# Hybrid decoder layer on eight cores: the first activations of the output stage in three loads, and the last unit's head pairs earlier

### What does this kernel compute?

```python
# D_MODEL 1024, SEQ 2048, BATCH 16; 8 MLA heads, 4 GLA heads (key 64, value 128)
h = rmsnorm(x, norm_in_g)
cq, ckv, kr, gate_mla, gq, gk, gv, gk_low, gate_gla, merge_a, merge_b = split_in(h @ w_in)
...
o_mla = mla_attention(q_nope, q_rope, k_nope, k_rope, v_mla)       # causal softmax
y_a = (o_mla * silu(gate_mla)) @ w_mla_br
...
o_gla = rmsnorm(gla_chunked(qg, kg, vg, log_a), gla_norm_g)        # recurrent over chunks
y_b = (o_gla * silu(gate_gla)) @ w_gla_br
merged = sigmoid(merge_a) * y_a + sigmoid(merge_b) * y_b
x = x + merged @ w_out
e = rmsnorm(p @ w_ple, ple_norm_g)
x = x + sigmoid(rmsnorm(x, ple_gate_norm_g) @ w_ple_gate) * e
return rmsnorm(x, final_norm_g)
```

### Which lines change?

- The transfer of `hu_first` slices 0 to 7 is issued once head pair 29 is done, ahead of the last unit's `ua` store; slices 12 to 15 follow behind that store's issue, and slices 8 to 11 once the store has landed. The first gate product waits for the first piece alone, the first branch product for the other two (signal `G_u0_in`).
- ScalarE does pairs 28 and 29 at the start of the last unit's first step, 30 at that step's end and 31 at the start of the second step. GpSimd does 28, 29 and 30 after step 24 and 31 after step 25.
- The last unit's windows change: the third step has K1, G0, G1, the fourth G2, G3. (The three programs run `todo[:1]`, `todo[1:-1]` and `todo[-1:]`; ScalarE `todo[:-1]` and `todo[-1:]`.)
- VectorE's `finish(31)` moves behind the products of m = 4 of stage P.

```diff
             def window(u, t):
-                return [w for w in WINDOWS[t] if u < 7 or w[0] != "M"] if u < 8 else []
+                if u == 7 and t > 1:
+                    return [[("K", 1), ("G", 0), ("G", 1)], [("G", 2), ("G", 3)]][t - 2]
+                return WINDOWS[t] if u < 8 else []
...
-                hu0_in = signal("G_hu0_in")
+                hu0_in, u0_in = signal("G_hu0_in"), signal("G_u0_in")
...                                                    # sync (SP)
                     for u in range(8):
                         if u >= 2:
                             store(u - 2)
+                        if u == 7:
+                            sp.wait_ge(*ua_done.at(29))
+                            sp.dma_start(out=hu_first[:, 0:8, :], in_=hu[0, :, 0:8, :]).then_inc(*hu0_in.mark(0, by=16))
                         sp.wait_ge(*ua_done.at(4 * u + 3))
                         sp.dma_start(out=hu[ORDER[u], :, 8:12, :], in_=ua).then_inc(*ua_out.mark(u, by=16))
...
-                    sp.dma_start(out=hu_first[:, 0:8, :], in_=hu[0, :, 0:8, :]).then_inc(*hu0_in.mark(0, by=16))
+                    sp.wait_ge(*u_out[0].at(0))
+                    sp.dma_start(out=hu_first[:, 12:16, :], in_=hu[0, :, 12:16, :]).then_inc(*u0_in.mark(0, by=16))
                     sp.wait_ge(*ua_out.at(7))
-                    sp.wait_ge(*u_out[0].at(0))
-                    sp.dma_start(out=hu_first[:, 8:16, :], in_=hu[0, :, 8:16, :]).then_inc(*hu0_in.mark(1, by=16))
+                    sp.dma_start(out=hu_first[:, 8:12, :], in_=hu[0, :, 8:12, :]).then_inc(*u0_in.mark(1, by=16))
...                                                    # gpsimd, step n = 4 * u + t
-                        if u < 7 and t < 2:
+                        if u < 6 and t < 2:
                             pair(4 * (u + 1) + 2 * t)
                             pair(4 * (u + 1) + 2 * t + 1)
+                        elif n == 24:
+                            pair(28)
+                            pair(29)
+                            pair(30)
+                        elif n == 25:
+                            pair(31)
...                                                    # scalar, ahead of the step's work
-                            if u < 8 and t in (1, 2):
+                            if u == 7 and t == 0:
+                                pair(28)
+                                pair(29)
+                            elif u == 7 and t == 1:
+                                pair(31)
+                            elif u < 7 and t in (1, 2):
                                 pair(4 * u + 2 * t - 1)
...                                                    # scalar, behind it
-                            if u < 8 and t < 2:
+                            if u < 7 and t < 2:
                                 pair(4 * u + 2 * t)
+                            if (u, t) == (7, 0):
+                                pair(30)
...                                                    # vector, end of stage G
                     finish(30)
-                    finish(31)
+                    return finish
...                                                    # tensor, early_merge
+                    if (m, w) == (0, 0):
+                        last(pe, "G_u0_in")
                     if (m, w) == (0, 1):
                         last(pe, "G_wgl_in")
                     merge_branch(pe, 0, m, w, 2)
...                                                    # vector, stage P
                     for m in range(EARLY, 8):
                         products(0, m)
+                        if m == EARLY:
+                            finish(31)
```

More of the change, by code:

```diff
@@ L1721, in scalar, with vector @@
                     drain(act, "P")
-                def vector(dve):
+                def vector(dve, finish):
                     def products(g, m):
@@ L1837, in _ @@
                 mla[4](dve)
-                gla[4](dve, opening[3])
-                out_[4](dve)
+                out_[4](dve, gla[4](dve, opening[3]))
     return nc, ({n: sg_.values for n, sg_ in signals.items()}, {n: sg_.total for n, sg_ in signals.items()})
```

### What does the profiler show before the change?

How to read it: one execution, slowest core, us unless ns; L and a number is a source line. 1 busy time by engine, 2 the same in 40 slices (tenths; PEclk the granted TensorE clock), 3 DMA queues, 4 the chain that set the end, 5 groups by cost and what they waited for, 6 DMA issues and landing times.

```text
span 1439.1 us, 24459 instructions; the slowest of 8 cores (1431.2 to 1439.1 us)
## 1 busy us (share of the span) xinstructions
PE 1301.6 (90%) x6768; PEld 601.2 (42%) x6768; DVE 719.5 (50%) x950; ACT 771.0 (54%) x1167; POOL 458.6 (32%) x609
## 2 busy tenths in 40 slices
PE   3758889897899999999999699999999999999993
PEld 1324444444344444444444244444444444444441
DVE  4656454436444113655556344555555555555565
ACT  2547577776578986666666223333333333333343
POOL 2322122113203003455554233333333333333341
PEclk9989999999899999999999899999999999999997
DMA  8577558626324916678884526353534353534511
GB/s 206 156 185 163 148 113 181 154 89 158 84 83 113 160 61 161 132 159 204 175 184 104 115 85 184 77 137 75 133 80 137 77 139 81 140 81 81 126 47 61
DMA packets 123007, 180.84 MB, mean 126 GB/s; under 512 B 71663, under 2 KB 84352, under 8 KB 119680
## 3 DMA queue, kind: packets, MB, share of 16 engines
q1 hardware_dynamic: 103824, 138.32, 37.8%
q0 software_dynamic: 19056, 40.98, 14.5%
HBM read 124.15 MB, written 53.08 MB: 123 GB/s over the span
## 4 chain that ended last, share of the span: by engine, by line
PE 70%; issue 7%; ACT 7%; DVE 5%; DMA 4%; POOL 4%; SPq 1%; DVEq 0%; ACTq 0%; POOLq 0%
PE ps L1366 15%; PE ps L1506 8%; PE ps L418 7%; PE ps L1480 7%; PE ps L1373 7%; PE ps L437 7%; PE ps L329 5%; PE ps L876 3%; PE ps L893 3%; PE ps L1497 2%; ACT pT L647 2%; PE ps L375 1%; DMA hu<-hu 1%; DMA hTG<-x 1%; POOL hu L1042 1%
## 5 line engine op out<-in xcount | busy, mean ns | idle before, releaser
L647 ACT ACTIVATE pT<-ps 128x1024 bf16<-128x1024 f32 (+1 forms) x320 | 277.6, 894 | 114.7 <-PE ps L421 53.0
L418 PE MATMUL ps<-qT,kT 96*128 96x512 bf16 (+3 forms) x640 | 181.2, 352 | 18.7 <-ACT pT L647 11.5
L437 PE MATMUL ps<-pT,V 128*128 128x512 bf16 (+3 forms) x640 | 167.1, 350 | 2.9 <-DVE oc L739 2.8
L1366 PE MATMUL ps<-hu,wP 128*128 128x512 bf16 x512 | 122.5, 382 | 12.0 <-DMA hu<-hu 9.8
L1366 PE MATMUL ps<-wreg,wP 128*128 128x512 bf16 x512 | 120.9, 379 | 0.8 <-DVE t L1401 0.4
L1506 PE MATMUL ps<-wpg,x1nT 128*128 128x512 bf16 x512 | 117.4, 383 | 4.0 <-ACT x1nT L1677 4.0
L893 PE MATMUL ps<-hTG,wreg 128*128 128x512 bf16 x520 | 117.3, 379 | 1.4 <-ACT vs L1115 1.4
L1394 ACT ACTIVATE sa<-ps 128x512 bf16<-128x512 f32 x112 | 66.3, 592 | 96.2 <-DVE t L1401 52.1
L418 PEld LDWEIGHTS ps<-qT,kT 96*128 96x128 bf16 x640 | 62.7, 98 | 99.5 <-issue 60.1
L1609 POOL TENSOR_TENSOR stP<-stP,powc 128x1 f32<-128x1 f32 x64 | 32.8, 512 | 210.9 <-ACT junkP L1691 205.6
L1754 DVE TENSOR_TENSOR et<-et,sig 128x1024 f32<-128x1024 f32 x32 | 39.2, 1225 | 114.8 <-ACT sig L1684 114.7
(11 more groups left out here) (208 smaller groups left out, 2385.1 us busy)
## 6 DMA issues: line engine op xcount, KB each, us to landing
raw<-oc POOLq DMA_DIRECT2D x32, 512.0 KB, 4.5
xtP<-x SPq DMA_DIRECT2D x28, 512.0 KB, 5.3
out<-xtP SPq DMA_DIRECT2D x28, 512.0 KB, 4.0
xt<-x SPq DMA_DIRECT2D x26, 512.0 KB, 5.2
hTG<-hu SPq DMA_DIRECT2D x8, 1024.0 KB, 14.9
wreg<-hu SPq DMA_DIRECT2D x4, 2048.0 KB, 12.9
hu<-hu SPq DMA_DIRECT2D x3, 2048.0 KB, 13.3
hu<-hT SPq DMA_DIRECT2D x4, 1024.0 KB, 8.4
```

Source lines behind the costliest of these rows:

```text
L418: ins = pe.matmul(ps[o][:, c0:512], lhsT=kT[0:96, 2 * i + hh, T * 128:(T + 1) * 128], rhs=qT[b % 2][0:96, 2 * i + hh, c0:512], start=True, ...
L437: ins = pe.matmul(ps[o][:, c0:512], lhsT=V[:, T, i, hh:hh + 2, :].rearrange("p a d -> p (a d)"), rhs=pT[:, f % 4, hh, c0:512], start=j == ...
L647: act.activation(out=pT[:, f % 4, :, c0:512], in_=big[:, score_bank(f):score_bank(f) + 2, c0:512], func=AF.Exp, scale=SCALE).then_inc(*pro ...
L1366: ins = pe.matmul(ps[b][:], lhsT=wP[:, k, w * 1024 + m * 128:w * 1024 + (m + 1) * 128], rhs=hus[g % 2][:, k, :], start=k == 0, stop=k == 7)
```

### How long did it take before?

| | us |
|---|---|
| time, median of 3 | 1440.57 (1440.34 to 1441.54) |
| the profiled execution's own time | 1440.8 |
| its span, slowest core (core 5) | 1439.1 |
| spans of the eight cores | 1431.2 to 1439.1 |
| TensorE busy | 1301.6 (90%) |
| ScalarE busy | 771.0 (54%) |
| VectorE busy | 719.5 (50%) |
| GpSimd busy | 458.6 (32%) |

### What was predicted before the run?

The prediction took TensorE to set the pace at the seam until it runs out of input. Terms -9.0 and -1.6, with about 1 us left open, gave 1440.6 - 9.6 = 1431.0 us, range 1427.5 to 1435.5.

### Did it help?

New time over old: 0.9961, so close to no change.

The change made the kernel faster by less than was forecast. Its median is 1436.49 us (20 executions) against 1442.52 us for the kernel before on the same chips; the ratio is 0.9961 with a 95% interval of 0.9948 to 0.9975, so 3.6 to 7.5 us less. A second comparison on one chip gave 0.9962 (0.9946 to 0.9979). The forecast was 1431.0 us (1427.5 to 1435.5), 9.6 us less.

The account below looks back on a forecast made before the run.

Parts of the forecast that it names:

- work ahead of the wait: Last unit of stage G: the second copy of ("G", 3), 1.90 us, goes, but only ahead of the new wait.
- the gate product fills the wait: Seam into stage P: the gate product needs only slices 0 to 7, issued some 9 us earlier, so fills TensorE's 9.85 us wait.
- the eight matmuls at their full pace: First gate product at the seam: its eight matmuls took 3.46 us behind the wait instead of 1.90.
- the early head pairs are worth nothing: Last unit: ScalarE's two early pairs lose about 2.5 us before the exponentials; GpSimd's last pair ends near 795, as before.
- the mask of step 27: TensorE's 2.72 us wait at 799.55 in the last unit, said to shrink by what the early head pairs lost.
- finish(31): Before stage P's first late product: TensorE's 1.67 us wait for it goes, and later PE-bound steps move along; -1.6 in the sum.
- The 1 us that the prediction left open for new waits on loads: Second stage's loads: about 1 us of the gain set aside for new waits there.
- the branch product 9 us earlier: Start of stage P: the branch product would start at about 806.4 and not 815.7; about 9 us gained, -9.0 in the sum.
- priced by halving: Last piece of the hu_first load: half as large, so 11.79 / 2 = 5.9 us after an issue at about 800.5.

### Why was the prediction right in direction and too large in size?

Times below are counted on each core from LG, a small product at the start of the last unit of stage G, ahead of all that the change touches. "The turns" are the transposes right behind stage P's first branch product, and the residual product is the first one with `w_out`.

**The main cause.** Group 0's activations are loaded in three pieces, and the first gate product waits for slices 0 to 7 alone. Before, TensorE stood idle for them, 9.85 us on the slowest core, and then took 3.46 us for eight matmuls that take 1.89 after. With the load alone put back as before, all else of the change kept, the kernel took 1.001 times the time of the kernel before (0.9993 to 1.0027), while the whole change gives 0.9961 (0.9948 to 0.9975). The mean core took 1434.9 us with the load put back, 1435.0 before and 1429.1 changed. That kernel also lacks the second copy of the unit ("G", 3), 1.90 us of TensorE's work, so this gains nothing that the time shows by itself, as the prediction said of work ahead of the wait. The split load, with the gate product that it lets start, thus carries the measured gain.

**Right: the gate product fills the wait.** The prediction said that it needs slices 0 to 7 only and would run inside the wait. With three loads, but the gate product waiting for all of them, the turns came 42.2 us after LG in the one execution that was profiled; changed 38.2, before 44.7. About 4.0 us of the gain at this point are this. Slices 0 to 7 were issued 17.5 us after LG on average instead of 24.2, so 6.7 us earlier where some 9 were forecast. This cost nothing, as they landed 11 us ahead of the gate product on core 3.

**Right: the eight matmuls at their full pace.** The prediction named the 3.46 us behind the wait against 1.90 without one; changed they take 1.89 on all cores. The granted clock goes with it. On core 5 of the kernel before, the granted clock was half (1.2 of 2.4 GHz) while TensorE stood idle, and 0.81 on average in the stretch in which it worked again; on core 3 of the changed kernel it was full in both halves of the seam. Columns: stretch, its length, busy time and instructions of PE, PEld, DVE, ACT and POOL, granted clock, DMA share, GB/s. Core 5 before, then core 3 after:

```profile
806.00:812.30 6.30, 0.00 (x0) 0.00 (x0) 0.00 (x0) 0.00 (x0) 0.00 (x0) 0.50 1.02 223
812.30:821.00 8.70, 8.46 (x48) 3.78 (x49) 2.66 (x6) 3.59 (x6) 0.79 (x2) 0.81 0.13 25
```

```profile
805.00:810.00 5.00, 3.85 (x29) 1.72 (x27) 2.12 (x6) 1.89 (x4) 1.23 (x2) 1.00 1.06 251
810.00:815.00 5.00, 4.57 (x38) 2.28 (x37) 2.87 (x7) 2.79 (x5) 0.00 (x0) 1.00 0.37 71
```

This agrees with the Trainium skill, "TensorE: Matmul & The Clock Gate", section "What's actually happening": "the default state is throttled, and activity releases the throttle."

**Right in the main: the early head pairs are worth nothing.** The prediction took 2.5 us off for them on ScalarE and gave the same back at the mask of step 27, which VectorE writes and TensorE waits for. TensorE waited 2.59 us for the exponentials, and the last pair ended 23.95 us after LG on average, against 23.8 before. Of the 2.72 us wait for the mask 1.16 us stayed on core 3, with 0.54 us new one step earlier, so less was given back than taken. With the pairs back in their old places the first gate product started 33.7 us after LG instead of 34.4, but the turns came at 38.2 us, as with the whole change, and the mean core took 1428.3 us against 1429.1. The wait for the last load took up the rest.

**Right where it was read, not shown in the time: finish(31).** The 1.67 us wait of TensorE for VectorE's `finish(31)` was to go, and it went: 54.9 us from the turns to the first residual product before, 53.35 after, 54.84 with this one move undone. Yet the kernel with the load put back has this shorter stretch too (53.1) and is no faster than the kernel before, and the one execution with this move undone was no slower than the changed kernel. Whether these 1.6 us reach the end isn't settled. The 1 us that the prediction left open for new waits on loads was 0.4: ten of sixteen cores need 52.95 to 53.0 us for this stretch and the mean is 53.35, with a new wait of 1.6 us for the next group's activations on core 3.

**Wrong: the branch product 9 us earlier.** The prediction had this product, which needs slices 8 to 15, start at 806.4 us instead of 815.7, and this is the term of its sum that was mis-sized. It measured about 6.0 us: the first branch product starts 43.3 us after LG before and 37.3 after (eight cores, two executions of each). Two things were in it:

- The start before was read from one row of the slowest core, whose DMA wait was 9.85 us. Counted from LG its branch product starts at 44.7 us, the eight cores' mean at 43.3. The wait was 4.3 to 9.9 us among the cores of that one profile. That is 1.4 us of gain that the average core never had to give.
- The last piece was priced by halving: 11.79 / 2 = 5.9 us. It was issued a little earlier than expected (28.7 us after LG on average, forecast 29.5), but took 7.51 us on core 3, 9.13 on core 1 and 7.33 on core 4, and 8.4 on average over sixteen cores. The branch product was forecast at 35.4 us (806.4 - 770.98) and started at 37.3: 1.9 us.

Not all of the 1.9 us is the load's. TensorE itself came to the gate product 34.4 us after LG, behind a 1.1 us wait for ScalarE, and needs 1.7 to 1.9 us for it. So the branch product could not have started before about 36.2, 0.8 us behind the forecast, had the piece landed on time. On the three of sixteen cores where it waited for nothing it started at 36.4 to 36.6.

Why halving failed is read from the rows: the traffic beside the load did not halve with it. On core 3 after, the first piece, 1 MB issued at 792.14 us with nothing beside it, landed in 5.2 us, less than the last half megabyte took. The views of the DMA (line, KB, median us to landing) show this for the stretch 790 to 795 us, then the queues (packets, MB, share of the 16 engines) in 805 to 810 us:

```profile
hu<-hu SPq DMA_DIRECT2D x1, 1024.0 KB, 5.2
```

```profile
q0 software_dynamic: 343, 0.67, 75.5%
q1 hardware_dynamic: 154, 0.59, 30.9%
```

While the last piece was on its way, the queue of the two `w_gla` loads (q0) moved more bytes than the one of the activations (q1) and took over twice its share of the engines. On q1 the load of slices 12 to 15, issued at 799.40 us, took 7.1 us, so it too was still landing for the first 3.1 us of the last piece. The 1 MB load before had the same neighbours: `w_gla`, and for its first 3.9 us the load of slices 0 to 7. In the same kind of stretch, 805 to 810 us, all traffic together moved at 229 GB/s on core 5 before and at 251 GB/s on core 3 after:

```profile
DMA packets 231, 1.14 MB, mean 229 GB/s; under 512 B 9, under 2 KB 9, under 8 KB 119
```

```profile
DMA packets 497, 1.26 MB, mean 251 GB/s; under 512 B 27, under 2 KB 27, under 8 KB 497
```

The Trainium skill, "DMA: Bandwidth & Descriptors", section "Queues, rings and completion order", says that each engine goes round-robin between the queues it has work for; this trace agrees as far as it goes, as both queues moved bytes in the same 5 us. No run here took the `w_gla` loads away, so that they caused the longer time, and how much of it, is argued from the rows and not shown by a run.

**Wrong, and only partly found: from the seam to the time.** By the two profiles of each kernel the seam gives 6.48 us up to the turns and 1.55 from there to the residual product, 8.0 in all, and the stretch from the first residual product to the end is unchanged (567.2 and 567.4). But over 41 and 24 executions the mean core gained 5.9 us and the time 5.3. The two profiled executions of the kernel before had a mean core of 1436.8 and 1436.5 us where the median execution has 1435.0; those of the changed kernel, 1429.1 and 1429.8, lie near its median of 1429.1. That distance makes 1.3 of the missing 2.1 us. The other 0.8 lie outside the seam: in the changed kernel's two profiles the stretch ahead of LG, which the change does not touch, was 0.6 us longer and the stretch behind the residual product 0.2. Whether the two executions before were long by chance, or something in them made them so, stays open. If it was their seam, the seam's gain in an ordinary execution is smaller than 8.0. The slowest of eight cores isn't the reason: it fell by 5.4 us, the mean core by 5.9.

**The range.** It reached 4.5 us above the forecast and had no room for the spread of the seam's own wait, which had been 4.3 to 9.9 us between the cores of one execution, and was 3.0 to 10.8 in the second.

### What carries over to other kernels?

A load that is waited for whole, but whose first consumer reads only a part, is worth splitting where the engine stands idle for it: the product that fills the wait also keeps the clock up. Price what such a wait gives back by the mean of all cores, not by the row of the slowest, and price a smaller piece of a load with the traffic beside it: half the bytes isn't half the time. Doing part of the work that feeds a store earlier leads nowhere when the engine behind it ends its last piece at the same moment: here GpSimd ended the last head pair 23.8 us after the same point in both orders on most cores.

### What was not expected of the hardware?

A transfer of 1 MB landed in 5.2 us with the DMA engines to itself on core 3, and transfers of 0.5 MB took 7.3 to 9.3 us beside the loads of `w_gla` on the software queue (float32 in DRAM, bf16 on the chip) and the load of slices 12 to 15. TensorE waits of 2.59 us, behind a stretch with no idle time, were followed by eight matmuls in 2.62 to 3.11 us instead of 1.89 on four of sixteen cores. On one of them, core 3, the granted clock was 1.00 in the 10 us before and 0.83 on average in the 10 us with the wait and what followed (first row below), so part of them ran at the lower clock. The place varies between cores and executions: on core 1 after, the four matmuls of the first branch product took 1.71 us instead of 1.02 (second row).

```profile
775.00:785.00 10.00, 7.41 (x44) 3.44 (x44) 5.36 (x9) 7.88 (x14) 0.66 (x1) 0.83 0.05 15
...
806.27 1.71 PE L1391 MATMUL ps<-hu,wml 128*128 128x512 bf16 x4 [2.07 <-DMA hu<-hu]
```
